# Five more down projections computed as seven products per quad, and modulation rows moved to the gate and up stages

## The diff under test

Down groups 0 to 2 of the first MLP and 0 and 1 of the FFN run as quads too; the FFN's quads add to `x`, and its gate and up stages form the sums of hidden tiles. The weights of these groups are laid out as quads. The accumulating DMAs of a stage's first quad are issued in the stage before, and the first half of a second quad's sum is loaded ahead of that quad's other blocks. The 24 modulation rows of the first MLP's down stages and the 12 of the FFN's go elsewhere: the gate and up stages of the FFN take 14, 22 and 20 rows where they took 6, 8 and 6. A quad stage counts 16 bank turns instead of 14. The core of the diff:

```diff
@@ -53,7 +53,7 @@
-QUAD, QUADS = 7, 2
+QUAD, QUADS, REST = 7, 2, 2
 U_A12, U_A11, U_A, U_B, U_C, U_D, U_A22 = range(QUAD)
 SHIFT = 1
 FG = 32
...
@@ -102,7 +102,8 @@
         if evac == "latent":
             inc.update(hi=about["nlat"], rhs=about["nlat"], sqa=about["nlat"], ss=about["nlat"] - 1)
         if evac == "gateup":
-            inc.update(gate=nblk // 2, hi=nblk // 2, rhs=nblk // 2)
+            parts = nblk // 4 * 3 if about.get("paired") else nblk // 2
+            inc.update(gate=nblk // 2, hi=parts, rhs=parts, pair=nblk // 4 if about.get("paired") else 0)
         if evac == "rise":
             inc.update(hi=8, rhs=8, sqa=8, ss=7)
         if evac == "relu2":
...
@@ -160,6 +161,10 @@
     def values(group, at):
 
         add("values", dict(n=1, vs=0 if at == 3 else 1, o=4 if at == 3 else 0), group=group, slot=at, rhs="h")
+
+    def quads(hid, first, dst="y"):
+
+        add("quads", dict(n=QUADS * QUAD, o=QUADS * QUAD + REST, quad=QUADS), r0=hid, first=first, dst=dst)
 
     def filler(nblk, chunks, nk, nout, **about):
...
@@ -223,13 +228,16 @@
     for g, nk in enumerate((8, 8, 6)):
         hid = counts["rhs"]
         if g == 0:
-            gemm("gateup", 4, "h", h, kouter=AHEAD, summed=summed)
-            gemm("gateup", 12, "h", h, f0=2, rows=6)
+            gemm("gateup", 4, "h", h, kouter=AHEAD, summed=summed, paired=True)
+            gemm("gateup", 12, "h", h, f0=2, rows=14, paired=True)
         else:
-            gemm("gateup", 2 * nk, "h", h, rows=(0, 8, 6)[g])
+            gemm("gateup", 2 * nk, "h", h, rows=(0, 22, 20)[g], paired=g == 1)
         if g == 2:
             take("g_m0", "r_m0")
-        gemm("acc", 8, "hid", hid, nk=nk, dst="x", first=False, sq=False, twin=g == 2, rows=(6, 6, 0)[g])
+        if g < 2:
+            quads(hid, False, "x")
+        else:
+            gemm("acc", 8, "hid", hid, nk=nk, dst="x", first=False, sq=False, twin=True)
     add("twin_begin")
     warm(4)
     add("twin", dict(aux=1))
...
@@ -264,7 +268,7 @@
                  go_on=ends > 0, **(last if g == 3 else {}))
         return hid
 
-    mlp(h, (0, 8, 8, 7), (8, 8, 8, 0), "g_kv", "g_m1", "r_m1", fore=1, old="r_f0")
+    mlp(h, (0, 8, 8, 7), (0, 0, 0, 0), "g_kv", "g_m1", "r_m1", fore=1, old="r_f0", paired=(0, 1, 2))
     hkv = renew("r_f0", "g_kv", 48, 1, dst="hid")
     h = norm("h", gain="g_m1", shift=64, splits=(1, 2))
     ckv, kv_at = counts["rhs"], counts["o"]
...
@@ -472,7 +479,8 @@
         ss_at = place[0]
         ss = sb("ss", [P, S])
         rstd = sb("rstd", [P, S])
-        pair_sum = at("pair_sum", [P, 3, HALF], F32, ss_at)
+        pair_sum_mlp = at("pair_sum", [P, 3, HALF], F32, ss_at)
+        pair_sum_ffn = at("pair_sum_ffn", [P, 3, HALF], F32, y_at)
         ada_raw = sb("ada_raw", [P, 2, D])
         c_row = sb("c_row", [P, D])
         ada_sum = sb("ada_sum", [P, ADA_ROWS])
...
@@ -756,13 +763,17 @@
         rise_sq = [scratch[:, i, :] for i in (0, 1, 3, 4)]
 
+        def pair_sum_of(s):
+
+            return pair_sum_ffn if s["evac"] == "gateup" else pair_sum_mlp
+
         def last_of(unit, n):
 
             return max(m for m in range(n) if SOURCE[m][0] == unit)
 
         def quad_bank(s, u):
 
-            return psum[:, (s["at"]["o"] + QUADS * QUAD + (0, 2, 1, 2, 1, 2, 3)[u]) % BANKS, :]
+            return psum[:, (s["at"]["o"] + (0, 2, 1, 2, 1, 2, 3)[u]) % BANKS, :]
 
         def quad_operand(u, k):
...
@@ -802,22 +813,36 @@
                 sp.dma_start(w_raw[:, n, :], wstream[n]).then_inc(raw_loaded[n], 16)
             sp.dma_start(con[:, :], consts).then_inc(con_loaded, 16)
 
+            def load_sum(n, quad, follows):
+
+                if follows:
+                    sp.wait_ge(sum_made, 2 * quad - 1)
+                    sp.wait_ge(wlo_done, n - U_A - QUAD + U_A11 + 1)
+                else:
+                    sp.wait_ge(wlo_done, n + 1 - RAW)
+                sp.dma_start(w_raw[:, n % RAW, :], wstream[SOURCE[n][1][0]]).then_inc(sum_begun, 16)
+
             for n in range(RAW, NB):
                 u, src, quad = SOURCE[n]
                 slot = n % RAW
+                follows = SOURCE[n - 1 - (u or 0)][0] == U_A22
                 if u in (U_B, U_C, U_D):
                     continue
-                sp.wait_ge(wlo_done, n + 1 - RAW)
-                made = 2 * sum(SOURCE[m][0] == U_C for m in range(n)) - (1 if SOURCE[n - 1][0] == U_C else 0)
-                if made and (u == U_A22 or any(SOURCE[m][0] is not None for m in range(n - RAW, n))):
-                    sp.wait_ge(sum_made, 2 * quad + 1 if u == U_A22 else 2 * quad if u is not None else made)
                 if u == U_A:
-                    sp.dma_start(w_raw[:, slot, :], wstream[src[0]]).then_inc(sum_begun, 16)
+                    if not follows:
+                        load_sum(n, quad, False)
                     if quad:
                         sp.wait_ge(wlo_done, last_of(U_D, n) + 1)
-                    sp.dma_start(w_diff[:, :], wstream[SOURCE[n - U_A + U_D][1][0]]).then_inc(diff_begun, 16)
-                else:
-                    sp.dma_start(w_raw[:, slot, :], wstream[src[0]]).then_inc(raw_loaded[slot], 16)
+                    sp.dma_start(w_diff[:, :], wstream[SOURCE[n + U_D - U_A][1][0]]).then_inc(diff_begun, 16)
+                    continue
+                if u == U_A12 and follows:
+                    load_sum(n + U_A, quad, True)
+                sp.wait_ge(wlo_done, n + 1 - RAW)
+                if u == U_A22:
+                    sp.wait_ge(sum_made, 2 * quad + 1)
+                elif SOURCE[n - RAW][0] is not None:
+                    sp.wait_ge(sum_made, 2 * (SOURCE[n - RAW][2] + 1))
+                sp.dma_start(w_raw[:, slot, :], wstream[src[0]]).then_inc(raw_loaded[slot], 16)
             for s in PLAN:
                 if s["kind"] == "tail":
                     for h in range(2):
...
@@ -849,18 +884,16 @@
                             pool.wait_ge(rope_done, 8)
                         load(v, v % 2)
                     done = upto
+                if s.get("ahead"):
+                    upto = s["at"]["ada"] + s.get("rows", 0) * (s["nblk"] - AHEAD) // s["nblk"]
+                    for v in range(done, upto):
+                        pool.wait_ge(ada_used, v - 1)
+                        load(v, v % 2)
+                    done = max(done, upto)
+                    weight_sums(s["at"]["n"] + s["nblk"], s["at"]["quad"])
                 if s["kind"] == "quads":
-                    for q in range(QUADS):
-                        n, k = s["at"]["n"] + q * QUAD, s["at"]["quad"] + q
-                        slot = (n + U_A) % RAW
-                        pool.wait_ge(sum_begun, 16 * (k + 1))
-                        pool.dma_start(w_raw[:, slot, :], wstream[SOURCE[n + U_A][1][1]], accum_op=ALU.add)\
-                            .then_inc(sum_loaded, 16)
-                        pool.wait_ge(sum_loaded, 16 * (k + 1))
-                        pool.sem_inc(raw_loaded[slot], 16)
-                        pool.wait_ge(diff_begun, 16 * (k + 1))
-                        pool.dma_start(w_diff[:, :], wstream[SOURCE[n + U_D][1][1]], accum_op=ALU.add)\
-                            .then_inc(diff_loaded, 16)
+                    for q in range(1, QUADS):
+                        weight_sums(s["at"]["n"] + q * QUAD, s["at"]["quad"] + q)
                 if s["kind"] == "renew":
                     for c in range(1, DT):
                         pool.wait_ge(held_done, DT * s["inst"] + c + 1)
...
@@ -1425,6 +1465,14 @@
                 dve.scalar_tensor_tensor(out=g2, in0=b22, scalar=-1.0, in1=b12, op0=ALU.mult, op1=ALU.subtract).then_inc(pair_step, 1)
                 dve.wait_ge(pair_step, 4 * p + 3)
                 dve.scalar_tensor_tensor(out=g4, in0=g2, scalar=-1.0, in1=b21, op0=ALU.mult, op1=ALU.subtract).then_inc(pair_step, 1)
+
+            def pair_lo(s, hi_at, i):
+
+                for part, (lo, val, hi) in enumerate(((hid_lo[:, 2 * i + 1, :], scratch[:, 1, :], hid_hi[:, 2 * i + 1, :]),
+                                                      (hid_lo[:, 2 * i, :], scratch[:, 0, :], hid_hi[:, 2 * i, :]),
+                                                      (sums_lo[:, :, i, :], pair_sum_of(s)[:, :, :], sums_hi[:, :, i, :]))):
+                    dve.wait_ge(hi_done, hi_at + part + 1)
+                    dve.tensor_tensor(lo, val, hi.bitcast(F32), ALU.subtract).then_inc(rhs_ready, 1)
 
             def weight_sum(n):
...
@@ -1464,7 +1512,7 @@
                         z = dve.tensor_copy(dst, bank)
                     else:
                         z = dve.tensor_tensor(dst, dst, bank, ALU.subtract if minus else ALU.add)
-                    z.then_inc(bank_free, 1)
+                    z.then_inc(bank_free, 1 + REST if (Q, u) == (QUADS - 1, U_A22) else 1)
 
                 sums = [n0 + Q * QUAD + u for Q in range(1, QUADS) for u in (U_B, U_C)]
                 for t in range(QUADS * QUAD):
...
@@ -1509,6 +1557,9 @@
```

(77 more changed lines are left out.)

## What the kernel has to compute

```python
# FFN of the first block, D_FF = 2816
g = jnp.einsum('bsd,df->bsf', h2, w_gate[l])
u = jnp.einsum('bsd,df->bsf', h2, w_up[l])
x = x + jnp.einsum('bsf,fd->bsd', jax.nn.silu(g) * u, w_down[l])
...
# the two later blocks, D_FF_2 = 4096
mod = c_act @ ada_w[l] + ada_b[l]
sh_m, sc_m, g_m, sh_f, sc_f, g_f = jnp.split(mod, 6, axis=-1)
...
h = modulate(rmsnorm_2(x, norm_g[l, 2]), sh_f, sc_f)
y = squared_relu_mlp(h, mlp_up_w[l], mlp_down_w[l])   # square(relu(h @ up)) @ down
x = x + g_f[:, None, :] * rmsnorm_2(y, norm_g[l, 3])
```

## Where the time went without the edit

| what | value |
|---|---|
| time, median of 3 | 1745.76 us (1743.88 to 1747.54) |
| profiled execution: its time, its span | 1746.19 us, 1743.9 us |
| TensorE matmul, busy | 1722.8 us (99%), 8568 instructions |
| VectorE, busy | 1176.3 us (67%) |
| ScalarE, busy | 657.2 us (38%) |
| modulation rows on VectorE | 112, 1219 ns each |
| DMA, mean over the span | 130 GB/s |

### Profiler output for the unedited kernel

How to read it: one execution, slowest core, us unless ns; L and a number is a source line. 1 busy time by engine, 2 the same in 40 slices (tenths; PEclk the granted TensorE clock), 3 DMA queues, 4 the chain that set the end, 5 groups by cost and what they waited for, 6 DMA issues and landing times. The chain is left out here.

```text
span 1743.9 us, 22659 instructions
## 1 busy us (share of the span) xinstructions
PE 1722.8 (99%) x8568; PEld 1419.2 (81%) x8568; DVE 1176.3 (67%) x1755; ACT 657.2 (38%) x1021; POOL 109.7 (6%) x170
## 2 busy tenths in 40 slices
PE   9999999999999999999999999999999999999998
PEld 8767777888888888888888888887777889898987
DVE  7866555655555576878656565678675986777766
ACT  5236544322222353243423232344444453434341
POOL 0000000000000000100100000002000110000001
PEclk9999999999999999999999999999999999999999
DMA  7321112454454434652255655531411336363651
GB/s 247 110 98 37 49 49 73 148 176 138 144 175 139 144 105 133 217 194 97 74 182 179 207 179 210 165 121 54 133 49 49 97 85 180 86 182 86 182 168 49
DMA packets 64697, 226.20 MB, mean 130 GB/s; under 512 B 7520, under 2 KB 9696, under 8 KB 64416
## 3 DMA queue, kind: packets, MB, share of 16 engines
q1 hardware_dynamic: 45936, 158.10, 26.9%
q0 software_dynamic: 18384, 66.33, 13.5%
q10 hardware_dynamic: 288, 0.59, 0.1%
HBM read 222.11 MB, written 2.10 MB: 129 GB/s over the span
## 5 line engine op out<-in xcount | busy, mean ns | idle before, releaser
L902 ACT ACTIVATE w_hi<-w_raw 128x1024 fp32r<-128x1024 f32 x295 | 310.2, 1053 | 348.2 <-PE psum L2241 240.9
L1321 DVE TENSOR_TENSOR w_lo<-w_raw,w_hi 128x1024 fp32r<-128x1024 f32 x295 | 360.6, 1222 | 114.5 <-ACT w_hi L902 107.4
L2239 PE MATMUL psum<-h_hi,w_hi 128*128 128x512 f32 x1056 | 411.8, 390 | 0.0
L2240 PE MATMUL psum<-h_lo,w_hi 128*128 128x512 f32 x1056 | 410.9, 389 | 0.0
L2241 PE MATMUL psum<-h_hi,w_lo 128*128 128x512 f32 x1056 | 410.8, 389 | 0.0
L2239 PEld LDWEIGHTS psum<-h_hi,w_hi 128*128 128x128 f32 x1056 | 198.2, 188 | 42.0 <-issue 0.5
L2241 PEld LDWEIGHTS psum<-h_hi,w_lo 128*128 128x128 f32 x1056 | 198.2, 188 | 41.4
L2240 PEld LDWEIGHTS psum<-h_lo,w_hi 128*128 128x128 f32 x1056 | 198.2, 188 | 41.2 <-issue 0.5
L2239 PE MATMUL psum<-hid_hi,w_hi 128*128 128x512 f32 x536 | 208.5, 389 | 0.0
L2240 PE MATMUL psum<-hid_lo,w_hi 128*128 128x512 f32 x536 | 208.5, 389 | 0.0
L2241 PE MATMUL psum<-hid_hi,w_lo 128*128 128x512 f32 x536 | 208.5, 389 | 0.0
(11 more groups left out here) (377 smaller groups left out, 2589.6 us busy)
## 6 DMA issues: line engine op xcount, KB each, us to landing
w_raw<-in_wstream SPq DMA_DIRECT2D x283, 512.0 KB, 4.0
ada_raw<-in_ada POOLq DMA_DIRECT2D x112, 512.0 KB, 3.9
w_diff<-in_wstream SPq DMA_DIRECT2D x6, 512.0 KB, 6.0
w_raw<-in_wstream POOLq DMA_DIRECT2D x6, 512.0 KB, 5.4
w_diff<-in_wstream POOLq DMA_DIRECT2D x6, 512.0 KB, 5.5
x<-in_xT SPq DMA_DIRECT2D x8, 256.0 KB, 5.8
outT<-x SPq DMA_DIRECT2D x16, 128.0 KB, 1.8
con<-in_consts SPq DMA_DIRECT2D x1, 1032.0 KB, 10.2
```

The costliest lines, as they stand in the source:

```text
L902: act.activation(w_hi[:, slot, :], w_raw[:, slot, :], ACT.Copy).then_inc(whi_done, 1)
L1321: dve.tensor_tensor(w_lo[:, slot, :], w_raw[:, slot, :], w_hi[:, slot, :].bitcast(F32), ALU.subtract).then_inc(wlo_done, 1)
L2239: pe.matmul(bank, w_hi[:, slot, w], hi[:, ra + k, :], start=k == 0, stop=False)
L2240: pe.matmul(bank, w_hi[:, slot, w], lo[:, ra + k, :], start=False, stop=False)
```

## Measured

Slower: a run takes 0.64% more time than it did.

The kernel became slower: 1757.30 us (median of 5 runs, 1755.87 to 1760.95) against 1747.54 us before on the same chip. The ratio is 1.0064, with a 95% interval of 1.0047 to 1.0081. The forecast was 1730.5 us, with a range of 1723 to 1739.

What follows compares the result with a forecast made beforehand. TensorE, busy 99% of the span, was taken to bound the kernel. Savings of 16 us (products) and 3.6 us (earlier sums), less 4.5 us for rows, gave 15 us and a time of 1730.5 us, range 1723 to 1739.

Steps and rivals of the forecast that it cites:

- The gain of the products: Five new quad groups: 40.3 us of half-width matmuls each against 43.5 us for a plain down group, 16 us saved.
- the earlier load of the second quads' sums: Three groups already run as quads: VectorE's 4.0 us wait before the second sum goes, perhaps 1.2 us each, 3.6 us.
- the term for the rows: Ends of up steps ahead of quad stages: 1.22 us rows delay clearing A11 in four groups, 6.6 us, counted as 4.5.
- The case on the other side: Software queue makes rows or sums late at every group border, over 3 us per quad group: about 1750 us; slower 0.03.

## Review

### Why the prediction was wrong

- **The main cause: the modulation rows in the stages ahead of the quads (and in the FFN's third gate and up stage) hold VectorE, and TensorE waits for it. They cost 29.5 us, and the forecast allowed 4.5.** With the 72 rows of the FFN's gate and up stages and of the first MLP's up stages ahead of quads left out, and every quad in place, the kernel took 1727.8 us instead of 1757.3, and TensorE's idle time in these stages fell from 24.8 to 1.5 us. The 36 rows that the change moved account for 17.0 us of it (1740.3 us with them alone left out), the 36 that were in those stages before for 12.5 us. It takes both halves of the change: before it, with the same 36 rows in those stages and plain down stages behind them, TensorE waited at none of the four borders that the change puts ahead of quads.
- **The gain of the products was sized right.** The forecast had 3.2 us for each of five new groups, 16 us, and 3.6 us for the earlier load of the second quads' sums. Without the rows the gain was 18.4 us (1727.8 against 1746.2 us). The new quad stages then last 40.3 us in the MLP, as forecast, and 41.3 us in the FFN, against 43.5 us for a plain one: 14.0 us in all. Over the second MLP's quad groups, with no row in them, the early load gave 4.6 us; the forecast spread its 3.6 us evenly over three groups, and TensorE had waited in two of them, for 2.6 us, and run at the lower clock behind the longer wait.
- **The step that failed** was the term for the rows. The forecast counted only rows of 1.22 us at the end of the last block of a stage: 1 us in each of two MLP groups and 2.3 us in each of two FFN groups, 6.6 us, and then cut that to 4.5, as they might give some back. The other rows of these stages, and the FFN's third stage, it put at nothing, without a reason. TensorE's waits there were 4.2 and 2.3 us in the MLP, 3.4 and 8.4 us in the FFN, and 6.4 us behind the third stage, 24.7 us, before what the clock adds. Two things were left out.
  - VectorE's order has no slack left at the end of such a stage. Sums of hidden tiles, two sums of weights (1.22 us each) and the rows of all blocks but the last stand ahead of the low parts that the first products wait for. With the rows multiplied in 16 of 1024 columns only, but still waited for, the kernel took 1736.3 us, 21.0 less; that is 8.5 us more than with the rows left out, and all their loads were still made.
  - A row can be late, and VectorE then stands still with all that is behind it. GpSimd issues the rows in one order with the summed weights: at the end of the FFN's second group it waited 5.02 and 5.14 us for the halves of the sums, and VectorE then waited 5.64 us for the row. With the second halves of the sums taken away the kernel took 1745.3 us, 12.0 less; it also moved 16.8 MB less, and how much of the gain is due to that stays open. The two effects overlap and can't be added, and neither run isolates one of them.
- **The number of rows per block counts by itself.** The FFN's third stage has 20 rows in 12 blocks, one in 3.3 us, and no quads behind it. The forecast had given it no cost. In the changed kernel TensorE waits 6.4 us behind it. In the kernel before, with nothing but the rows moved, it waits 3.6 us there, and the kernel takes 6.6 us more (1752.8 against 1746.2 us). With two row buffers, each held from its load until VectorE has multiplied it, a row came only every 3.3 us over 20 us of the kernel with the rows crowded forward, though one was asked for every 3.0 us; no run had more buffers. The Trainium skill, in "DMA: Bandwidth & Descriptors", section "Anatomy of one DMA — SWDGE (gpsimd) path", fits a GpSimd-issued DMA as 2.0 us plus its bytes over 436e3 per us, by estimate 3.2 us for a row of 512 KB. The median from issue to landing in this case was 3.9 us, and it was up to 7.4 us around the busiest border.
- **The clock came on top.** The granted clock was 0.50 from 504 to 512 us, and 0.991 over the whole execution against 0.998 without the rows. Between the two profiled executions the spans differ by 32.7 us (1758.2 against 1725.5). TensorE's idle time in these stages explains 23.3 us of it (24.8 less 1.5). The same 9288 matmuls kept TensorE busy for another 9.2 us (1714.9 against 1705.7). By estimate 7.9 us of that are the clock: the busy time of each four us of the trace times the share of the clock that was missing, summed; without the rows the same sum is 0.0. The forecast had no term for it. The Trainium skill, "TensorE: Matmul & The Clock Gate", section "What's actually happening", has the array's clock gated down to 1.2 GHz by how busy TensorE has been. The granted clock of 0.50 around the stop agrees.
- **The case on the other side was named and underrated.** The forecast's worst case was a row or sum late at every border, 1750 us, and it gave 0.03 to any slower outcome. What came was of this kind, but not this case: waits of 2.3 to 8.4 us at four of the eight quad stages, and one at a place that the case did not name. It blamed late rows and sums alone, while VectorE's own work on the rows, taken away, gave more (21.0 us) than the halves of the sums that GpSimd waits for (12.0 us).
- **A cure I believed in failed.** With the rows kept off the last four blocks of each stage ahead of quads, and loaded ahead of the sums, the kernel took 1763.9 us: the rows came denser, VectorE waited 43.6 us for them, and TensorE's waits ahead of the quad stages hardly fell.

### What to carry to other kernels

When work moves from one stage to another, sum the receiving engine's queue over the last blocks of the receiving stage, in its own order, and set it against the time of the engine that bounds; a share of 67% over the whole span says nothing of slack at a border. Where small loads share an in-order queue with work that waits for DMAs, count how late they can be, and how often two buffers can turn. The Trainium skill ("DMA: Bandwidth & Descriptors", section "SWDGE vs HWDGE vs iDMA") ties an accumulating DMA to GpSimd and sends plain ones through the sync or scalar queue. Whether the rows, which are plain loads, would do better there no run here shows.

### What was not expected of the hardware

A stop of TensorE of some us can be paid twice: over the stop, and in a stretch at the half clock behind it. In the stretch from 620 to 624 us of the changed kernel TensorE was busy for 0.9 us at a granted clock of 0.50, and from 624 to 628 us it was busy throughout at 0.66 (each line: us, then busy us and instructions of PE, PEld, DVE, ACT and POOL, the granted clock, DMA share and GB/s):

```profile
616.00:620.00 4.00, 0.69 (x4) 0.23 (x2) 2.69 (x5) 1.02 (x2) 1.06 (x2) 0.99 0.92 340
620.00:624.00 4.00, 0.90 (x2) 0.80 (x3) 3.16 (x5) 2.04 (x3) 0.00 (x0) 0.50 0.71 262
624.00:628.00 4.00, 4.00 (x13) 3.12 (x13) 3.35 (x10) 1.45 (x2) 1.06 (x2) 0.66 0.54 166
628.00:632.00 4.00, 4.00 (x20) 3.30 (x19) 2.71 (x4) 3.08 (x6) 0.00 (x0) 1.00 0.71 221
```

Busy for four us, TensorE began 13 matmuls at the clock of 0.66, and 20 in the next four us at 1.00. Not every stop was followed by this. With only the 36 moved rows left out, TensorE was idle for 12.5 us in the FFN and the first MLP, with no single wait over 2.9 us, and the granted clock stayed at 1.00 there.
